# Which queue loads the transposed mem: SyncE's, between the first weights, or ScalarE's, ahead of everything

## The chip, the cores and the metric

The kernel runs on all eight cores of one Trainium2 chip. Each core computes 64 of the 512 output rows from inputs of its own in DRAM; nothing is sent between cores. The metric is device microseconds of the slowest core, and the median of three runs before the change is 543.56 us (542.32 to 544.45).

A core has five engines that run their own programs: TensorE (PE, whose weight loads are PEld), VectorE (DVE), ScalarE (ACT), GpSimd (POOL) and SyncE (SP). They meet through semaphores. SP, ACT and POOL can issue DMAs, each on a queue of its own; in the profile SP's queue is q1, ACT's is q10 and POOL's is q0. The transfers of all queues run on the core's 16 DMA engines.

## The reference

Two blocks in a row over x of 512 x 1024. The change lies in the loads of the first block's memory attention, so that part is shown whole; the rest is named.

```python
def mem_attn_branch(qc, mem, mem_norm_g, w_kv):      # mem: 256 x 1024
    mn = rmsnorm(mem, mem_norm_g)
    kv = mn @ w_kv                                   # 1024 x 1024
    km, vm = jnp.split(kv, 2, axis=-1)
    ...
    s = jnp.einsum('bshd,bmhd->bhsm', q, km) * (DH_C ** -0.5)
    p = jax.nn.softmax(s, axis=-1)
    return jnp.einsum('bhsm,bmhd->bshd', p, vm)

def first_block(x, mem, ...):
    h = rmsnorm(x, norm_g[l])
    proj = h @ w_in[l]
    # q, k, v, o, z_a, gates, u, z_b, qc, z_c
    # y_a = mlstm_branch * silu(z_a); y_b = pool_branch * silu(z_b); y_c = mem_attn_branch * silu(z_c)
    x = x + concat([y_a, y_b, y_c]) @ w_out[l]
    return rmsnorm(x, final_norm_g)
# second_block: input products, spatial gating, gated linear attention, feed-forward of 4096
```

## The kernel before

Products of the first block are made from pairs: every f32 operand is split into a high part (`..._hi`, rounded to fp32r, made on ACT by a copy) and a low remainder (`..._lo`, made on DVE as raw minus high), and PE makes three products of them (lines 629 to 631). So a block of weights goes through three hands: a DMA brings it to a raw buffer, ACT makes its high half, DVE its low half, and then PE may start.

Weights come in blocks of 1 MB, numbered by `block_list()`: 0 and 1 are the two halves of the key weights of mem (`km`), 2 and 3 the two halves of its value weights (`vm`), 4 and on the input weights. Blocks go to `RAW[n % 2]`, two buffers; block 2 has one of its own, `VM_RAW`. `load(n)` on SP waits until DVE's low part of block n - 2 is done (`w_lo`, so that the raw buffer is free) before it issues. SP runs strictly in order, so what stands behind a `load` waits with it.

The head of the program is what the change touches. The transposed mem `mem_t` (128 partitions x 8 chunks of 256 columns, 1 MB) is the other operand of the `km` product. It comes in three pieces: chunks 0-1 and 2-3 (256 KB each) and 4-7 (512 KB), with a semaphore each (`memt_in[0..2]`). SP issues them between the pieces of weight blocks 0 and 1 (lines 2545 and on in `block.sync`: `load_part` and `load_mem_t`, the DMAs themselves at L2527 and L2532). After them SP issues block 2 (L2546), the first two of the four 512 KB tiles of x (`load_x`, L2536), and then `load(3)` (L2517), the first that waits. Behind it stand the other two tiles of x, the thin weights and `load(4)`.

ACT issues two small loads of its own first (`load_constants`, L1364 and L1365): the vector columns (83 KB, `columns_in`), among them the gain by which mem is scaled, and the identity (64 KB, `ident_in`), which only PE's transposes and a later DVE step read. Then it loads its activation table and does one tiny activation, and goes through the pieces in this fixed order: high part of the first quarter of block 0 (L1606), wait for `columns_in`, mem chunks 0-1 (L1603), second quarter of block 0 (L1610), mem chunks 2-3, first half of block 1 (L1613), second half of block 0 (L1615), mem chunks 4-7, second half of block 1 (L1290), then block 2 (L1289, L1290). DVE makes the low parts in the same order (L1732 for weights, L2256 for mem).

PE starts with 36 matmuls of ones against ones on data that needs no load (`warm_up`, L731). Then it runs `km_part` five times: block 0 with chunks 0-1 (12 matmuls) and 2-3 (12), block 1 with chunks 0-3 (24), block 0 with chunks 4-7 (24), block 1 with chunks 4-7 (24). Then come blocks 2 and 3 against mem (48 matmuls), in the middle of block 3 the first 16 transposes of x (`turn_x`, L724), later the second 16, and from then on the input products.

Of the kernel before, what the change touches and what calls it, by code (L numbers as in the profile page):

```python
# [27 lines left out]
KC = D // P  # L28
# [95 lines left out]
def two_blocks(nc, a, out, m_spill):  # L124
# [10 lines left out]
    for n, (kind, name, (_, k0, k1, _, _)) in enumerate(block_list()):  # L135
        blocks.append((kind, name, a["w_blocks"][n].rearrange("p (k c) -> p k c", k=k1 - k0)))
    steps = {}
    for n, (_, name, _) in enumerate(blocks):
        steps.setdefault(name, []).append(n)
# [13 lines left out]
    def at(name, shape, offset, dt=f32):  # L153

        return nc.alloc_sbuf_tensor_at(name, shape, dt, offset=offset)

    def place(name, shape, dt=f32, size=4):

        n = int(np.prod(shape[1:])) * size
        t = at(name, shape, top[0], dt)  # L160
        top[0] += (n + 31) // 32 * 32
        return t
# [19 lines left out]
    VC = place("vector_columns_sb", [P, C_END])  # L182
# [45 lines left out]
    MEMT = at("mem_t", [P, KC, NMEM], A + 40 * K1)  # L228
# [114 lines left out]
    with ctx:  # L343
        bank = [ctx.enter_context(nc.psum_tensor(f"bank{b}", [P, 512], f32)) for b in range(8)]

        def sem(name):
            return ctx.enter_context(nc.semaphore(name))
# [12 lines left out]
        ident_in, columns_in, tables_in, thin_in, fg_in = (  # L360
            sem(s + "_in") for s in ("ident", "columns", "tables_and_masks", "thin", "final_g"))
# [7 lines left out]
        memt_in, mem_lo = [sem(f"mem_t_in{i}") for i in range(3)], sem("mem_t_lo")  # L369
# [175 lines left out]
        for i, (name, (_, k0, k1, c0, c1)) in enumerate(own_list()):  # L545
            own_blocks.setdefault(name, []).append((i, k0 % KC))
            streams.append(a["w_own"][i][:, 0:(k1 - k0) * (c1 - c0)].rearrange("p (k c) -> p k c", k=k1 - k0))
# [723 lines left out]
        def _(act):  # L1271
# [89 lines left out]

            def load_constants():

                act.dma_start(VC[:, :], a["vector_columns"]).then_inc(columns_in, 16)  # L1364
                act.dma_start(IDENT[:, :], a["c_ident"]).then_inc(ident_in, 16)  # L1365

            def mean_squares(dst, src, c, before=0):
# [181 lines left out]
            def w_out_operands():  # L1549
# [43 lines left out]
                key_weights_hi(3)  # L1593

            load_constants()
            act.wait_ge(ones_set, 1)
            act.activation(SSUM[:, 0:1], ONES[:, 0:1], ACT.Square)
# [913 lines left out]
        def _(sp):  # L2511
# [12 lines left out]
            def load_part(n, k0, k1, s):  # L2524

                c = slice(k0, k1)
                sp.dma_start(RAW[n][:, :].rearrange("p (k c) -> p k c", k=KC)[:, c, :], blocks[n][2][:, c, :]).then_inc(s, 16)  # L2527

            def load_mem_t(k0, k1, s):

                c = slice(k0, k1)
                sp.dma_start(MEMT[:, c, :], a["mem_t"].rearrange("p (k m) -> p k m", k=KC)[:, c, :]).then_inc(memt_in[s], 16)  # L2532

            def load_x(j):

                sp.dma_start(RES[:, j, :], a["x"][0, j * P:j * P + P, :]).then_inc(x_in[j], 16)  # L2536

            load_part(0, 0, 2, w0_loaded[0])
            load_mem_t(0, 2, 0)
            load_part(0, 2, 4, w0_loaded[1])  # L2540
            load_mem_t(2, 4, 1)
            load_part(1, 0, 4, w1_loaded)
            load_part(0, 4, 8, w_loaded[0])
            load_mem_t(4, 8, 2)
            load_part(1, 4, 8, w_loaded[1])
            sp.dma_start(four_chunks(VM_RAW), blocks[2][2]).then_inc(vm0_loaded, 16)  # L2546
            load_x(0)
# [161 lines left out]
```

## Time and profile before

| | |
|---|---|
| median of three runs | 543.56 us (542.32 to 544.45) |
| the profiled execution's own time | 541.26 us |
| its span on the slowest core (core 6) | 539.3 us |
| spans of the eight cores | 528.0 to 539.3 us |
| busy share on that core: PE, DVE, ACT | 96%, 58%, 42% |
| moved by DMA | 112.69 MB, 209 GB/s over the span |
| chain that ended last: PE, DMA | 82%, 11% |

The profiled execution took 2.3 us less than the median of the three runs, and 2.0 us of its own time lie outside the span. The page is of core 6. PE is busy nearly throughout, but its digits in the first slices are lower, and the DMA digits there are high: the head of the program waits for data, and the rest for PE.

### The profile page before, as it was taken

How to read it: one execution, taken by the hardware profiler on the slowest of the kernel's cores; microseconds unless marked ns; L12 is line 12 of the kernel's file. 1: busy time of each engine (PE TensorE's matmuls, PEld its weight loads, DVE VectorE, ACT ScalarE, POOL GpSimd, SP SyncE). 2: the span in 40 equal slices, each digit the busy share in tenths (PEclk: the TensorE clock that was granted, in tenths of full speed). 3: DMA queues.
4: the chain of work that ended last, by engine and by line, in shares of the span. 5: the costliest groups of instructions: out<-in, count | busy, mean ns of one | idle time of the engine just before them, and what ended most of it. 6: DMA issues, size and time to landing. Idle time of an engine off the chain costs nothing.

```text
span 539.1 us, 6830 instructions; the slowest of 8 cores (528.0 to 539.3 us)
## 1 busy us (share of the span) xinstructions
PE 515.6 (96%) x2769; PEld 382.3 (71%) x2769; DVE 311.4 (58%) x443; ACT 227.8 (42%) x301; POOL 36.0 (7%) x62
## 2 busy tenths in 40 slices
PE   6799999999999999999999999999999999999964
PEld 5786888888888888888888887863766945533321
DVE  2469767787877876677899768555248222300002
ACT  3577557547744316735355346455343210011000
POOL 0033101000000010000000102100001002000000
PEclk9999999999999999999999999999999999999998
DMA  7795677570422221320286667999949999999992
GB/s 187 223 336 223 164 285 188 95 218 3 154 80 79 78 79 33 111 94 23 103 273 193 115 225 239 329 349 324 338 136 311 306 318 337 306 362 337 343 382 84
DMA packets 14271, 112.69 MB, mean 209 GB/s; under 512 B 2076, under 2 KB 2908, under 8 KB 5536
## 3 DMA queue, kind: packets, MB, share of 16 engines
q1 hardware_dynamic: 12080, 101.21, 54.4%
q0 software_dynamic: 1792, 10.76, 10.0%
q8 instruction: 22, 0.36, 0.3%
q10 hardware_dynamic: 368, 0.28, 0.2%
q14 instruction: 9, 0.07, 0.1%
HBM read 111.98 MB, written 0.27 MB: 208 GB/s over the span
## 4 chain that ended last, share of the span: by engine, by line
PE 82%; DMA 11%; DVE 3%; SPq 1%; issue 1%; ACT 1%; POOL 0%; POOLq 0%; DVEq 0%
PE bank L629 19%; PE bank L631 19%; PE bank L630 19%; PE bank L1052 12%; DMA own_w<-in_w_own 6%; DMA w_raw_vm<-in_w_blocks 3%; PE bank L1131 3%; PE bank L724 2%; DMA w_raw<-in_w_blocks 2%; PE bank L840 2%; PE bank L1200 1%; SPq L2527 1%; DVE w_lo L1732 1%; PE bank L1087 1%; PE bank L1214 1%
## 5 line engine op out<-in xcount | busy, mean ns | idle before, releaser
L629 PE MATMUL bank<-act_t_hi,w_hi 128*128 128x512 f32 x224 | 88.0, 393 | 0.0
L631 PE MATMUL bank<-act_t_hi,w_lo 128*128 128x512 f32 x224 | 87.3, 390 | 0.0
L630 PE MATMUL bank<-act_t_lo,w_hi 128*128 128x512 f32 x224 | 87.2, 389 | 0.0
L1732 DVE TENSOR_TENSOR w_lo<-w_raw,w_hi 128x2048 fp32r<-128x2048 f32 (+2 forms) x25 | 46.4, 1864 | 34.5 <-ACT w_hi L1290 23.5
L631 PEld LDWEIGHTS bank<-act_t_hi,w_lo 128*128 128x128 f32 x224 | 42.0, 188 | 8.9
L630 PEld LDWEIGHTS bank<-act_t_lo,w_hi 128*128 128x128 f32 x224 | 42.1, 188 | 8.5
L629 PEld LDWEIGHTS bank<-act_t_hi,w_hi 128*128 128x128 f32 x224 | 42.1, 188 | 8.5
L2403 DVE BATCH_NORM_STATS2 bn<-bank 128x6 f32<-128x512 f32 x2 | 1.4, 700 | 70.0 <-PE bank L1052 70.0
L1290 ACT ACTIVATE w_hi<-w_raw 128x2048 fp32r<-128x2048 f32 (+1 forms) x19 | 33.7, 1773 | 8.4 <-PE bank L631 7.0
L1052 PE MATMUL bank<-own_w,hidden_t 128*64 128x512 f32 x128 | 28.7, 596 | 4.9 <-DMA own_w<-in_w_own 4.9
L1052 PE MATMUL bank<-own_w,h_t 128*64 128x512 f32 x128 | 28.1, 594 | 0.5 <-DVE h_t L2419 0.5
L1052 PE MATMUL bank<-own_w,x_t_chunk 128*64 128x512 f32 x128 | 28.3, 595 | 0.0
L629 PE MATMUL bank<-w_hi,y_left_hi 128*128 128x512 f32 x72 | 28.2, 392 | 0.0
L631 PE MATMUL bank<-w_hi,y_left_lo 128*128 128x512 f32 x72 | 28.1, 390 | 0.0
L630 PE MATMUL bank<-w_lo,y_left_hi 128*128 128x512 f32 x72 | 28.0, 389 | 0.0
L1052 PEld LDWEIGHTS bank<-own_w,hidden_t 128*64 128x64 f32 x128 | 8.9, 137 | 23.3 <-issue 17.3
L1884 DVE SCALAR_TENSOR_TENSOR qk<-bank,vector_columns_sb,qk 128x511 f32<-128x511 f32 (+2 forms) x24 | 17.9, 748 | 8.2 <-ACT qk L1480 7.6
L1052 PEld LDWEIGHTS bank<-own_w,h_t 128*64 128x64 f32 x128 | 9.8, 137 | 16.8 <-issue 16.2
L1052 PEld LDWEIGHTS bank<-own_w,x_t_chunk 128*64 128x64 f32 x128 | 8.8, 137 | 17.0 <-issue 17.0
L1712 ACT ACTIVATE relu_rows<-bank 128x512 f32<-128x512 f32 x4 | 2.4, 598 | 42.6 <-PE bank L1052 42.6
L1501 ACT ACTIVATE y_left_hi<-y 128x1024 fp32r<-128x1024 f32 x9 | 9.4, 1053 | 22.1 <-PE bank L631 16.7
L629 PE MATMUL bank<-act_t_hi,k_w_hi 128*128 128x256 f32 x64 | 18.6, 290 | 0.0
(395 smaller groups left out, 1106.4 us busy)
## 6 DMA issues: line engine op xcount, KB each, us to landing
own_w<-in_w_own SPq DMA_DIRECT2D x30, 2048.0 KB, 19.6
w_raw<-in_w_blocks SPq DMA_DIRECT2D x19, 1024.0 KB, 5.8
w_vo_sums<-in_vo_quadrants POOLq DMA_DIRECT2D x4, 1024.0 KB, 7.9
w_out_sums<-in_wo_quadrants POOLq DMA_DIRECT2D x4, 1024.0 KB, 9.2
own_w<-in_w_own SPq DMA_DIRECT2D x4, 1024.0 KB, 35.4
w_vo_sums<-in_vo_quadrants SPq DMA_DIRECT2D x3, 1024.0 KB, 6.0
residual<-in_x SPq DMA_DIRECT2D x4, 512.0 KB, 12.2
w_out_sums<-in_wo_quadrants SPq DMA_DIRECT2D x2, 1024.0 KB, 8.8
```

The source lines that it names most:

```text
L629: pe.matmul(dst, lh, rh, start=start, stop=False, skip_group_check=onto)
L630: pe.matmul(dst, lh, rl, start=False, stop=False, skip_group_check=onto)
L631: return pe.matmul(dst, ll, rh, start=False, stop=stop, skip_group_check=onto)
L724: last = pe.transpose(dst[:, tile_of(i)], src(i), IDENT[:, :])
L840: last = pe.matmul(dst[:, c:c + P + 1], PP[h % 2][:, w:w + P], V[:, i, h, :], start=i == 0, stop=i == j)
L1052: last = pe.matmul(dst[half(e), :], x, w[:, kk, 512 * e:512 * e + 512], start=fresh and k == 0, stop=bool(end) and k == KC - 1)
L1087: last = pe.matmul(dst[0:6 * THIN, :], LOW_W[:, k, :], x[:, k, :], start=k == 0 and x is TH, stop=k == KC - 1 and x is TL)
L1131: last = pe.matmul(dst[i][:, :], X1O[:, k, :], w[:, kk, 512 * i:512 * i + 512], start=False, stop=k == KC - 1)
L1290: act.activation(WH[slot_of(n)][:, c0:w], raw_of(n)[:, c0:w], ACT.Copy).then_inc(w_hi, 1)
L1501: act.activation(wo_left(x)[0][:, :, :], wo_left_of(x), ACT.Copy).then_inc(x_hi, 1)
L1732: return dve.tensor_tensor(dst, src, hi.bitcast(f32), ALU.subtract)
L1884: ins = dve.scalar_tensor_tensor(QK[:, c, back:S], b[:, 0:S - back], col(C_CW + 8 * (3 - back) + c), QK[:, c, back:S], ALU.mult, ALU.add)
```

## The change

The three `mem_t` pieces move from SP's program to ACT's. ACT issues, ahead of everything else: chunks 0-1, the vector columns, chunks 2-3, chunks 4-7, the identity. SP's list keeps the weights in the same order with nothing between them. Semaphores, destinations, sizes and all waits stay; PE's, DVE's and POOL's programs are the same row for row.

```diff
             def load_constants():
-                act.dma_start(VC[:, :], a["vector_columns"]).then_inc(columns_in, 16)
+                mem_t = a["mem_t"].rearrange("p (k m) -> p k m", k=KC)
+                for i, c in enumerate((slice(0, 2), slice(2, 4), slice(4, 8))):
+                    act.dma_start(MEMT[:, c, :], mem_t[:, c, :]).then_inc(memt_in[i], 16)
+                    if i == 0:
+                        act.dma_start(VC[:, :], a["vector_columns"]).then_inc(columns_in, 16)
                 act.dma_start(IDENT[:, :], a["c_ident"]).then_inc(ident_in, 16)
...
-            def load_mem_t(k0, k1, s):
...
             load_part(0, 0, 2, w0_loaded[0])
-            load_mem_t(0, 2, 0)
             load_part(0, 2, 4, w0_loaded[1])
-            load_mem_t(2, 4, 1)
             load_part(1, 0, 4, w1_loaded)
             load_part(0, 4, 8, w_loaded[0])
-            load_mem_t(4, 8, 2)
             load_part(1, 4, 8, w_loaded[1])
             sp.dma_start(four_chunks(VM_RAW), blocks[2][2]).then_inc(vm0_loaded, 16)
```

SP's program from its first DMA to block 4, before; `w_raw_49` and `w_raw_50` are the raw buffers of even and odd blocks, `residual` is x:

```order
L2527 DMA w_raw_49<-in_w_blocks 128x512
L2532 DMA mem_t<-in_mem_t 128x512
L2527 DMA w_raw_49<-in_w_blocks 128x512
L2532 DMA mem_t<-in_mem_t 128x512
L2527 DMA w_raw_50<-in_w_blocks 128x1024
L2527 DMA w_raw_49<-in_w_blocks 128x1024
L2532 DMA mem_t<-in_mem_t 128x1024
L2527 DMA w_raw_50<-in_w_blocks 128x1024
L2546 DMA w_raw_vm_140<-in_w_blocks 128x2048
L2536 DMA residual<-in_x 128x1024 x2
L2517 DMA w_raw_50<-in_w_blocks 128x2048
```

and the same stretch now:

```order
L2531 DMA w_raw_49<-in_w_blocks 128x512 x2
L2531 DMA w_raw_50<-in_w_blocks 128x1024
L2531 DMA w_raw_49<-in_w_blocks 128x1024
L2531 DMA w_raw_50<-in_w_blocks 128x1024
L2542 DMA w_raw_vm_140<-in_w_blocks 128x2048
L2535 DMA residual<-in_x 128x1024 x2
L2521 DMA w_raw_50<-in_w_blocks 128x2048
```

The three rows of `mem_t` are gone, nothing else changed places.

ACT's program from its first DMA to its first mem chunks, before:

```order
L1364 DMA vector_columns_sb<-in_vector_columns 128x166
L1365 DMA ident<-in_c_ident 128x128
L1597 ACT_TABLE_LOAD
L1597 ACTIVATE row_sum<-ones 128x1
L1606 ACTIVATE w_hi_53<-w_raw_49 128x512
L1603 ACTIVATE mem_t_hi<-mem_t,vector_columns_sb 128x256 x2
```

and now:

```order
L1366 DMA mem_t<-in_mem_t 128x512
L1368 DMA vector_columns_sb<-in_vector_columns 128x166
L1366 DMA mem_t<-in_mem_t 128x512
L1366 DMA mem_t<-in_mem_t 128x1024
L1369 DMA ident<-in_c_ident 128x128
L1601 ACT_TABLE_LOAD
L1601 ACTIVATE row_sum<-ones 128x1
L1610 ACTIVATE w_hi_53<-w_raw_49 128x512
L1607 ACTIVATE mem_t_hi<-mem_t,vector_columns_sb 128x256 x2
```

Three issues stand ahead of the table load that were not there, and the vector columns stand behind one piece of mem; ACT's order of work on the data is the same.

## Rows read from the trace of the kernel before

**Rows 1.** Cores: span, mean granted clock of TensorE; spans of all eight.
```profile
core 1: 530.0 us, clock 0.996
...
core 4: 539.1 us, clock 0.996
...
core 6: 539.3 us, clock 0.992
```
**Rows 2.** SP's queue, core 6: start, us of issue, line, out<-in, how many.
```profile
1.18 0.42 SPq L2532 DMA_DIRECT2D mem_t<-in_mem_t  x1
...
2.12 0.43 SPq L2532 DMA_DIRECT2D mem_t<-in_mem_t  x1
...
5.63 2.14 SPq L2532 DMA_DIRECT2D mem_t<-in_mem_t  x1
...
24.91 0.33 SPq L2517 DMA_DIRECT2D w_raw<-in_w_blocks  x1
```
**Rows 3.** Chain that ended last, core 6: start, us, what.
```profile
9.34 16.07 DMA w_raw_vm<-in_w_blocks
...
28.91 8.94 DMA w_raw<-in_w_blocks
```
**Rows 4.** ACT, core 6, in order of time: start, us, operation, wait before it.
```profile
6.69 0.63 ACT L1606 ACTIVATE w_hi<-w_raw 128x512 fp32r<-128x512 f32 x1 [3.53 <-DMA w_raw<-in_w_blocks]
9.06 0.91 ACT L1603 ACTIVATE mem_t_hi<-mem_t,vector_columns_sb 128x256 fp32r<-128x256 f32 x2 [1.74 <-DMA mem_t<-in_mem_t]
...
12.21 0.91 ACT L1603 ACTIVATE mem_t_hi<-mem_t,vector_columns_sb 128x256 fp32r<-128x256 f32 x2 [1.52 <-DMA mem_t<-in_mem_t]
13.48 1.06 ACT L1613 ACTIVATE w_hi<-w_raw 128x1024 fp32r<-128x1024 f32 x1 [0.36 <-DMA w_raw<-in_w_blocks]
15.91 1.06 ACT L1615 ACTIVATE w_hi<-w_raw 128x1024 fp32r<-128x1024 f32 x1 [1.38 <-DMA w_raw<-in_w_blocks]
19.14 1.71 ACT L1603 ACTIVATE mem_t_hi<-mem_t,vector_columns_sb 128x256 fp32r<-128x256 f32 x4 [2.17 <-DMA mem_t<-in_mem_t]
22.57 1.06 ACT L1290 ACTIVATE w_hi<-w_raw 128x1024 fp32r<-128x1024 f32 x1 [1.73 <-DMA w_raw<-in_w_blocks]
```
**Rows 5.** Stretches, core 6: us, busy by engine, PEclk, DMA share, GB/s.
```profile
3.00:4.50 1.50, 1.50 (x9) 1.50 (x8) 0.00 (x0) 0.16 (x1) 0.00 (x0) 1.00 0.85 158
4.50:6.00 1.50, 1.50 (x15) 1.50 (x14) 0.00 (x0) 0.00 (x0) 0.00 (x0) 1.00 1.08 124
...
15.00:18.00 3.00, 3.00 (x16) 3.00 (x15) 1.79 (x2) 1.06 (x1) 0.00 (x0) 0.50 0.92 199
18.00:21.00 3.00, 2.81 (x22) 2.63 (x21) 1.55 (x5) 1.71 (x4) 0.00 (x0) 0.94 0.97 270
```
**Rows 6.** The same view of core 1, same columns.
```profile
4.50:6.00 1.50, 1.50 (x16) 1.50 (x15) 0.00 (x0) 0.40 (x1) 0.00 (x0) 1.00 1.03 348
...
12.00:15.00 3.00, 3.00 (x27) 3.00 (x27) 2.92 (x6) 2.66 (x5) 0.00 (x0) 1.00 1.03 396
```
**Rows 7.** DMA issues of the first 25 us, core 6: KB, us to landing.
```profile
w_raw<-in_w_blocks SPq DMA_DIRECT2D x2, 256.0 KB, 7.2
mem_t<-in_mem_t SPq DMA_DIRECT2D x2, 256.0 KB, 8.9
...
vector_columns_sb<-in_vector_columns ACTq DMA_DIRECT2D x1, 83.0 KB, 6.1
```
**Rows 8.** DVE, core 6, in order of time, columns as in rows 4.
```profile
23.66 1.22 DVE L1732 TENSOR_TENSOR w_lo<-w_raw,w_hi 128x1024 fp32r<-128x1024 f32 x1 [2.30 <-ACT w_hi L1290]
```
**Rows 9.** PE, core 6, in order of time, columns as in rows 4.
```profile
10.23 0.36 PE L629 MATMUL bank<-mem_t_hi,w_hi 128*128 128x256 f32 x1 [3.21 <-DVE mem_t_lo L2256]
...
24.99 0.36 PE L629 MATMUL bank<-mem_t_hi,w_hi 128*128 128x256 f32 x1 [1.52 <-issue]
...
42.13 2.60 PE L724 MATMUL bank<-ident,x_normed 128*128 128x128 f32 x16 [1.31 <-DVE act_t_lo L2045]
```
**Rows 10.** Stretch of core 4, columns as in rows 5.
```profile
15.00:18.00 3.00, 2.21 (x19) 2.04 (x18) 1.92 (x2) 1.06 (x1) 0.00 (x0) 1.00 0.99 178
```

More of the change, by code:

```diff
@@ L2527, in load_part @@
                 sp.dma_start(RAW[n][:, :].rearrange("p (k c) -> p k c", k=KC)[:, c, :], blocks[n][2][:, c, :]).then_inc(s, 16)
-            def load_mem_t(k0, k1, s):
-                c = slice(k0, k1)
-                sp.dma_start(MEMT[:, c, :], a["mem_t"].rearrange("p (k m) -> p k m", k=KC)[:, c, :]).then_inc(memt_in[s], 16)
             def load_x(j):
```

## Prediction

> **What bounds the kernel now.** I read the cores first [rows 1]. All eight run the same program, yet core 1 ends 9.3 us before core 6, and the times lie in two groups (528.0 to 530.0 and 536.5 to 539.3 us). The metric is that of the slow group, so the change is worth what it does on a core like core 6.
>
> Next come the stretches of the head. On core 6 the DMA engines are busy for 0.85 to 1.08 of the time and move only 124 to 270 GB/s [rows 5]; core 1 moves 348 and 396 GB/s at the same share [rows 6]. So the head of a slow core is bound by how fast its 16 busy engines move bytes, and not by who asks for them. ACT's rows say the same: before every piece it waits for a DMA, from 0.36 to 3.53 us [rows 4].
>
> Then I asked which piece decides. The last pieces of weight blocks 0 and 1 and of mem land at 19.14 (mem chunks 4-7) and 22.57 us (second half of block 1) [rows 4]. After the latter come ACT's high half, 1.06 us, and DVE's low half, 23.66 to 24.88 [rows 8], and at that instant SP, which had waited, issues `load(3)` at 24.91 [rows 2]; PE, idle for 1.52 us, goes on at 24.99 [rows 9]. Behind `load(3)` stand two tiles of x and block 4, whose landing 8.94 us after its issue at 28.91 is on the chain [rows 3]. From 42.13 on, PE sets the time [rows 9]. So the landing at 22.57 is the event to follow: a shift of it goes nearly whole into the end, and a shift of anything before it does only if it grows past what waits there.
>
> **The change, part by part.** *Issue time.* SP loses three issues of 0.42, 0.43 and 2.14 us, 3.0 in all [rows 2]. The chain of waits does run through SP's issues up to block 2's at 9.34, which would put these 3.0 us on the path. But block 2 then takes 16.07 us to land [rows 3], with 3 MB of its own queue ahead of it, and the engines are busy all that while [rows 5]. An earlier issue only lengthens its stay in the queue: I take 0, and keep -3.0 as one end. The Trainium skill, "DMA: Bandwidth & Descriptors", section "Issuing engines are not separate DMA queues", says that DMAs of all engines run on the same 16 DMA engines and that issuing from several saves only the sequencer's issue time. By that rule the gain could be at most these 3.0 us; the busy shares agree with its first half.
>
> *Bytes.* What has to land before block 1's low half can be made does not change: 2 MB of weights, 1 MB of mem, 83 KB of vector columns. Even with the mem pieces on another queue ACT handles them before L1290, so the bytes ahead of the event are the same under any sharing. At the same rate it stays at 22.5 us. The rate is the unknown. Two queues at work are seen only early, with the two small loads: core 6 then moved 158 and 124 GB/s, against 199 and 270 later with one queue [rows 5]. But core 1 moved 348 with both at work [rows 6], so the low rate does not come with the second queue. If two queues cost that much, the stretch in which both work would be slower: between the landings at 6.69 and 19.14 core 6 moved 2.37 MB in 12.45 us, 190 GB/s by the sizes of its pieces [rows 4]; at 141, the mean of the two early stretches, it takes 16.8, some 4.3 us more. If two queues drew more, at most the 1 MB of mem would come for nothing: 1 MB / 235 GB/s = 4.5 us less (235 is the mean of 199 and 270). I take 0, since the engines show no idle share to give, and keep both ends.
>
> *Order of landing.* This does change. The first weight piece (256 KB) and the vector columns (83 KB) were issued together on two queues and landed after 7.2 (median of two pieces) and 6.1 us [rows 7], though one has three times the bytes: the queues take turns by pieces of a row, of which every transfer here has 128, rather than by bytes. (The Trainium skill, same page, section "Queues, rings and completion order", says that each DMA engine goes round the queues at packet granularity, which fits.) So I pair the lists: first weights with mem 0-1, second with the vector columns, then block 1's half with mem 2-3, block 0's half with mem 4-7, block 1's second half with the identity. To turn bytes into times I use before's landings, with the bytes ahead of each: 0.34 MB at 6.69, 0.66 at 9.06, 1.17 at 12.21, 1.68 at 13.48, 2.19 at 15.91, 2.71 at 19.14, 3.22 at 22.57 [rows 4]. Then the first weights and mem 0-1 land at 0.51 MB, about 8.0; the vector columns at 0.85, about 10; block 1's half and mem 2-3 at 1.62, about 13.3; block 0's half and mem 4-7 at 2.64, about 18.7; block 1's second half with all 3.22 MB at 22.5. So mem 0-1 is held by the vector columns and is some 0.9 us later than 9.06, mem 2-3 is 1.1 later, block 0's second half 2.8 later, mem 4-7 0.4 earlier.
>
> *Does it fit under 22.5?* ACT has 1.06 us (block 0's half) and 1.71 us (four chunks) from 18.7 on, done at 21.5, a microsecond before the event. DVE is done with its share at some 22.7, before L1732 at 23.66. PE then runs 24 matmuls on chunks 4-7; at 0.11 us each (27 in 3.0 us at the full clock [rows 6]) from 21.5 they end at about 24.2, before 24.99. So all the later pieces are hidden under the same landing.
>
> *ACT's own issues.* Five instead of two, ahead of the table load. At SP's short price (0.43) ACT is free 1.3 us later; at SP's long price for the later ones (2.14 [rows 2]) it is free by about 6. With the table load and the first activation that is still before or at the first landing at 8.0. I take 0; this is cover of 3.53 us before L1606 [rows 4], and were it gone, the rest of the order has waits of 0.36 to 2.17 in it to catch up.
>
> **Sum.** 0 + 0 + 0 against a profiled execution of 541.26 us with a span of 539.3; the median of the runs is 543.56, 2.3 above it, and the forecast stands on that: **543.5 us**.
>
> **The rivals.**
> *Faster: the issue time or the second queue does count.* If SP's 3.0 us moved block 2 and x forward, or the two queues drew a better share on the slow cores, the time is 543.5 - 3.0 = 540.5 (at the far end, -4.5, 539.0). For it: the chain runs through SP's issues, and the slow cores do move less than core 1, so there is room in the chip. Against: the busy share of 0.92 to 1.08, the 16.07 us of block 2 in the queue, and that `load(3)` waits for DVE, not for SP's list.
>
> *Slower: TensorE's clock.* On core 6 the granted clock is 0.50 (1.2 of 2.4 GHz) at 15 to 18 us, and back by 21 [rows 5]; core 4 keeps the full clock there [rows 10], and both end at 539 [rows 1], so one such stretch costs nothing. Before it fell, PE had stood idle for 3.21 us ahead of its first mem product [rows 9]. The new order starts PE's second product 1.1 us later and its third as late, so PE is idle more, and the low clock may come on all slow cores and last past 25 us. A matmul then takes 0.19 (16 in 3.0 us) and not 0.11 us; the 48 on chunks 4-7 take 3.8 us more, of which PE's gap of 1.31 before the second transposes [rows 9] takes up a part: +2.5, and up to +5 if the next product (48 longer matmuls) is slow in part as well. I price it at +3.5: 547.0. It decides from the point at which the low clock lasts beyond about 28 us. [...]
>
> *The change does nothing that it says.* ACT's issues are held up so far that mem comes as late as before or later. As long as mem 4-7 lands before 20 us this is 543.5 again, and in the same case.
>
> **How the numbers follow.** No change 0.77, faster rival 0.13, slower rival 0.10. A difference of under 0.5% (2.7 us) is about what a measurement of this kernel can tell from none; the faster rival at -3.0 lies just outside of it and the slower at +3.5 too, so these are also the chances of faster, same and slower. The range takes in the spread of the runs before (-1.2 and +0.9), the end of -3.0 and the lower end of the clock's price (+2.5), a little wider on either side: 540.3 to 546.5. The far ends of the sharing, -4.5 and +4.3, stay out, since each needs an extreme share over the whole stretch.
>
> **What would show it.** On the slow cores of the changed kernel: L1290's counterpart still starts at 22 to 23 us and SP's next issue at 24.5 to 25.3; DMA share in 3 to 21 us about 0.9 to 1.0 at the same GB/s; the first mem chunks at ACT at about 10, the four last at about 19.5 to 20; core 1 still some 9 us faster than core 6. I am wrong if L1290 starts at 20 or earlier (the second queue or the issue time counted), or if the clock is 0.50 beyond 28 us and the second transposes start after 44.

## The result, and the profile after

The changed kernel takes 549.63 us (median of six runs, 547.73 to 550.96) against 544.61 us (542.32 to 544.96) for the kernel before in the runs beside it: a ratio of 1.010 with an interval of 1.008 to 1.012. That is 1% slower, about 5 us. The forecast was 543.5 us, no change, with a range up to 546.5: the time lies above it.

The profiled execution of the changed kernel took 550.92 us. It lies at the upper end of its six, and that of before (541.26) below all six of its own, so the two profiles differ by 9.7 us where the ratio says 5; a second profile of the changed kernel (below) took 545.73 us. PE's first mem product waits for the identity in both, only the size of the loss varies. Some executions of this program, whichever the kernel, are some per cent longer with a lower clock on some cores; the ratios leave them out, and the rows of experiments 1 and 2 are of cores whose clock was not lowered.

Cores, to be set beside [rows 1] (span, mean granted clock of TensorE):

```profile
core 0: 537.3 us, clock 0.988
core 1: 548.9 us, clock 0.977
...
core 3: 548.8 us, clock 0.982
...
core 6: 547.5 us, clock 0.974
```

There are still two groups of cores, but both have moved: the quick one was at 528.0 to 530.0 us and is at 537.3 to 539.5, the slow one was at 536.5 to 539.3 and is at 545.4 to 548.9. So whatever was added is on every core and costs 9 to 10 us there in this profile. The slowest core is core 1, and all rows that follow are of it unless another is named.

PE, in order of time (start, duration, instruction, in brackets the idle time ahead and what ended it); the answers to [rows 9]:

```profile
23.66 0.58 PE L629 MATMUL bank<-mem_t_hi,w_hi 128*128 128x256 f32 x1 [16.31 <-DMA ident<-in_c_ident]
24.04 0.41 PE L630 MATMUL bank<-mem_t_lo,w_hi 128*128 128x256 f32 x1
...
37.60 0.28 PE L631 MATMUL bank<-mem_t_hi,w_lo 128*128 128x256 f32 x1
37.78 0.47 PE L629 MATMUL bank<-w_hi,mem_t_hi 128*128 128x512 f32 x1
...
50.56 2.25 PE L724 MATMUL bank<-ident,x_normed 128*128 128x128 f32 x16
52.56 0.47 PE L629 MATMUL bank<-act_t_hi,w_hi 128*128 128x512 f32 x1
```

Here is the answer. Before, PE's first mem product started at 10.23 us after 3.21 us of waiting for DVE. Now it starts at 23.66 us after 16.31 us of waiting, and what ended the wait is the identity, a 64 KB load that this product doesn't use. The five `km` parts, which had been spread over 10 to 28 us as their data came, now run in one piece: the first of their 96 products starts at 23.66, the last at 37.60. The first input product (`act_t_hi`) comes at 52.56; before, on core 6, it came at

```profile
44.49 0.47 PE L629 MATMUL bank<-act_t_hi,w_hi 128*128 128x512 f32 x1
```

That is 8.1 us earlier. From there to the end the changed kernel takes 548.9 - 52.56 = 496.3 us and the kernel before 539.3 - 44.49 = 494.8, so 8.1 of the 9.6 us between these two cores lie in the head. The other 1.5 us lie at the very end, where the chain of the kernel before runs through a last load (`own_w`, weights of the second block):

```profile
496.46 33.85 DMA own_w<-in_w_own
```

On core 1 of the changed kernel this load starts at 504.56, again 8.1 us later, and takes 35.31 us.

The chain that ended last now runs through the identity (start, length, what), where in [rows 3] it ran through block 2 and block 4:

```profile
4.81 18.81 DMA ident<-in_c_ident
23.66 0.58 PE bank L629
```

The waits of the first 60 us, longest first (engine, line, what it waited for: total, times, longest), show who stands behind PE:

```profile
PE bank L629 <- DMA ident<-in_c_ident: 16.3, 1, 16.3
...
ACT k_mem L1475 <- PE bank L631: 12.1, 2, 11.0
```

ACT's rows, the answers to [rows 4]:

```profile
1.66 3.12 ACTq L1366 DMA_DIRECT2D mem_t<-in_mem_t  x2
4.81 2.09 ACTq L1369 DMA_DIRECT2D ident<-in_c_ident  x1
6.93 1.28 ACT L1601 ACT_TABLE_LOAD   x1 [6.93 <-issue]
8.38 0.63 ACT L1610 ACTIVATE w_hi<-w_raw 128x512 fp32r<-128x512 f32 x1
...
10.30 0.91 ACT L1607 ACTIVATE mem_t_hi<-mem_t,vector_columns_sb 128x256 fp32r<-128x256 f32 x2 [1.30 <-DMA vector_columns_sb<-in_vector_columns]
...
13.82 0.91 ACT L1607 ACTIVATE mem_t_hi<-mem_t,vector_columns_sb 128x256 fp32r<-128x256 f32 x2 [2.10 <-DMA mem_t<-in_mem_t]
...
17.75 1.06 ACT L1619 ACTIVATE w_hi<-w_raw 128x1024 fp32r<-128x1024 f32 x1 [2.07 <-DMA w_raw<-in_w_blocks]
...
19.91 1.70 ACT L1607 ACTIVATE mem_t_hi<-mem_t,vector_columns_sb 128x256 fp32r<-128x256 f32 x4 [1.11 <-DMA mem_t<-in_mem_t]
21.53 1.04 ACT L1290 ACTIVATE w_hi<-w_raw 128x1024 fp32r<-128x1024 f32 x1
...
33.60 0.39 ACT L1475 ACTIVATE k_mem<-bank 128x256 f32<-128x256 f32 x1 [11.04 <-PE bank L631]
...
35.33 1.05 ACT L1289 ACTIVATE w_hi<-w_raw_vm 128x1024 fp32r<-128x1024 f32 x1
```

Up to 21.53 us everything on ACT is about where it was: the last mem chunks at 19.91 (19.14 before), the second half of block 1 at 21.53 (22.57). Then ACT has to copy a finished `km` tile out of PE's bank (L1475), which stands in its order ahead of the high half of block 2 (L1289), and waits 11.04 us for it. PE itself waits for nothing from its first `km` product to its first input product, on any core of this profile, so the late block 2 and what follows it stay hidden behind PE's own work.

SP's issues, the answers to [rows 2]:

```profile
0.74 5.28 SPq L2531 DMA_DIRECT2D w_raw<-in_w_blocks  x5
...
23.85 0.33 SPq L2521 DMA_DIRECT2D w_raw<-in_w_blocks  x1
...
38.80 0.33 SPq L2521 DMA_DIRECT2D w_raw<-in_w_blocks  x1
```

`load(3)` is issued at 23.85, 1.1 us earlier than before. `load(4)`, which needs block 2 to have passed through ACT and DVE, goes out at 38.80 and not at 28.91.

The stretches (us, then busy time of PE, PEld, DVE, ACT, POOL, then granted clock, DMA share, GB/s), to be set beside [rows 5]:

```profile
18.00:21.00 3.00, 0.00 (x0) 0.00 (x0) 1.77 (x3) 1.89 (x4) 0.00 (x0) 0.50 0.93 328
...
24.00:27.00 3.00, 3.00 (x15) 3.00 (x15) 0.00 (x0) 0.00 (x0) 0.00 (x0) 0.50 0.80 266
...
30.00:33.00 3.00, 3.00 (x27) 3.00 (x26) 0.00 (x0) 0.00 (x0) 0.00 (x0) 1.00 0.36 137
```

At 18 to 21 us the DMA engines are at work (0.93) and PE does nothing at all; when it does start, the clock is at 0.50 (1.2 GHz) and 3 us hold 15 matmuls, where at full clock (2.4 GHz) they hold 27.

Last, the loads of the first 25 us (KB of each, median us from issue to landing), to be set beside [rows 7]:

```profile
mem_t<-in_mem_t ACTq DMA_DIRECT2D x2, 256.0 KB, 10.3
...
mem_t<-in_mem_t ACTq DMA_DIRECT2D x1, 512.0 KB, 17.8
vector_columns_sb<-in_vector_columns ACTq DMA_DIRECT2D x1, 83.0 KB, 9.1
ident<-in_c_ident ACTq DMA_DIRECT2D x1, 64.0 KB, 18.8
```

On the slowest core before, the identity took 8.0 us:

```profile
ident<-in_c_ident ACTq DMA_DIRECT2D x1, 64.0 KB, 8.0
```

It is the smallest load of the list and it now takes longest, since 1.1 MB of its own queue stand ahead of it and the queue shares the engines with SP's.

The wait itself is in the code of both kernels. PE's first mem product comes right behind a call of `turn_x` with an empty list of chunks, which transposes nothing but still waits. PE's order up to there is the same in both programs, with what each row waits for:

```
L731 MATMUL bank<-ones 128x128 [waits ones_set]
L731 MATMUL bank<-ones 128x128 x17
L629 MATMUL bank<-mem_t_hi,w_hi_53 128x256 [waits mem_t_lo,w_block0_to_4_early_parts_lo,ident_in]
```

### The profile page after: what moved, and what is told of

Its sections match the earlier page's. It is cut to its first block, busy times and chain, and to the rows that moved or that the text cites. A ratio compares the mean times of both kernels' runs of the same rounds, so it can differ in the third digit from the quotient of the medians.

```text
span 548.8 us, 6830 instructions; the slowest of 8 cores (537.3 to 548.9 us)
## 1 busy us (share of the span) xinstructions
PE 515.3 (94%) x2769; PEld 383.6 (70%) x2769; DVE 311.1 (57%) x443; ACT 227.4 (41%) x301; POOL 36.7 (7%) x62
## 4 chain that ended last, share of the span: by engine, by line
PE 86%; DMA 10%; DVE 2%; ACTq 1%; issue 1%; ACT 0%; POOL 0%; POOLq 0%; DVEq 0%
PE bank L629 20%; PE bank L631 20%; PE bank L630 20%; PE bank L1052 12%; DMA own_w<-in_w_own 7%; DMA ident<-in_c_ident 3%; PE bank L1131 3%; PE bank L724 2%; PE bank L840 2%; PE bank L1200 1%; PE bank L1087 1%; PE bank L1214 1%; PE bank L1109 1%; ACTq L1366 1%; PE bank L1144 1%
## 5 line engine op out<-in xcount | busy, mean ns | idle before, releaser
L629 PE MATMUL bank<-mem_t_hi,w_hi 128*128 128x256 f32 x32 | 10.3, 321 | 15.9 <-DMA ident<-in_c_ident 15.9
L1888 DVE SCALAR_TENSOR_TENSOR qk<-bank,vector_columns_sb,qk 128x511 f32<-128x511 f32 (+2 forms) x24 | 17.9, 747 | 8.0 <-ACT qk L1484 7.4
```

The costliest lines, as they stand in the source:

```text
L629: pe.matmul(dst, lh, rh, start=start, stop=False, skip_group_check=onto)
L1888: ins = dve.scalar_tensor_tensor(QK[:, c, back:S], b[:, 0:S - back], col(C_CW + 8 * (3 - back) + c), QK[:, c, back:S], ALU.mult, ALU.add)
```

## The experiments

The theory after the result: the loss is the wait on the identity ahead of PE's first mem product, now that the identity lands last. The rivals: the late mem pieces, the second queue or ACT's issues cost the time, and the identity is only the last of them to land; or TensorE's low clock costs it, whatever brought it about.

**1. The wait taken to where the identity is used.** The changed kernel, with the wait only in calls that transpose something:

```diff
             def turn_x(chunks):
-                pe.wait_ge(ident_in, 16)
+                if chunks: pe.wait_ge(ident_in, 16)
                 for c in chunks:
```

> The changed kernel, but TensorE waits for the identity only where it has transposes to make (chunks 0-3 of x), no longer ahead of its first mem product. The identity is still last on ScalarE's queue. Theory A (TensorE's first mem product stood waiting for the identity, which landed at 13.7 us on a fast and 23.6 us on a slow core): the loss goes, 544.6 us as before, within 1.5 us; first mem product at 10 to 13 us on slow cores. Theory B (two queues at work slow the loads of the head themselves): the loss stays, 549 to 550. Theory C (TensorE's low clock by itself, since mem's later pieces come late): less than half of the loss goes, 547 to 549.

Measured against before: 0.9985, interval 0.9965 to 1.0005. The whole loss is gone. The identity still lands late, on core 7

```profile
ident<-in_c_ident ACTq DMA_DIRECT2D x1, 64.0 KB, 17.7
```

after its issue, but PE no longer cares; what ends its wait is DVE's first mem part, as in [rows 9]:

```profile
10.44 0.35 PE L629 MATMUL bank<-mem_t_hi,w_hi 128*128 128x256 f32 x1 [3.41 <-DVE mem_t_lo L2260]
```

So neither the late landing by itself nor any other part of the new order costs time that a measurement can tell (the interval leaves up to 0.05% of loss); the wait on it does.

**2. The small loads first.** The wait stays, and ACT issues the vector columns and the identity ahead of all mem:

```diff
+                act.dma_start(VC[:, :], a["vector_columns"]).then_inc(columns_in, 16)
+                act.dma_start(IDENT[:, :], a["c_ident"]).then_inc(ident_in, 16)
                 for i, c in enumerate((slice(0, 2), slice(2, 4), slice(4, 8))):
                     act.dma_start(MEMT[:, c, :], mem_t[:, c, :]).then_inc(memt_in[i], 16)
-                    if i == 0:
-                        act.dma_start(VC[:, :], a["vector_columns"]).then_inc(columns_in, 16)
-                act.dma_start(IDENT[:, :], a["c_ident"]).then_inc(ident_in, 16)
```

> The changed kernel with another order on ScalarE's queue: vector columns, identity, then the three mem pieces. The wait on TensorE stays where it was. Theory A (the wait for the identity): 544.6 within 1.5 us, as the identity lands by about 9 us on a slow core. Theory B (two queues slow the loads): 549 to 550, as mem is still on ScalarE's queue. Theory C (low clock alone): 546 to 549.

Measured: 1.0014, interval 0.9994 to 1.0034. On core 6 the identity landed 6.7 us after its issue and PE again waited for DVE:

```profile
12.62 0.55 PE L629 MATMUL bank<-mem_t_hi,w_hi 128*128 128x256 f32 x1 [4.76 <-DVE mem_t_lo L2259]
```

The first mem product is 2.4 us later than before (10.23), yet the last `km` product of this core starts at 26.53, no later than the 27.82 of core 6 before: the work behind it has that much cover. At the end no loss is told from the scatter, though the interval leaves up to 0.3%. Mem on ACT's queue, with the wait in its old place, is thus at most a small part of the loss as long as the identity goes first.

**3. The identity late, and nothing else.** The kernel before, with mem on SP's queue as it was, and only the identity moved: SP issues it behind the last piece of block 1.

```diff
                 act.dma_start(VC[:, :], a["vector_columns"]).then_inc(columns_in, 16)
-                act.dma_start(IDENT[:, :], a["c_ident"]).then_inc(ident_in, 16)
...
             load_part(1, 4, 8, w_loaded[1])
+            sp.dma_start(IDENT[:, :], a["c_ident"]).then_inc(ident_in, 16)
```

> The kernel before, with one thing changed: the identity is issued by SyncE behind the last piece of weight block 1, and not by ScalarE at the start. Mem stays on SyncE's queue between the weights. Theory A: the late identity alone costs what the change cost, 549 to 551, with the first mem product at 21 to 24 us on slow cores. Theory B (two queues at work): no loss, 544.6, since mem has not moved.

Measured: 1.0093, interval 1.0074 to 1.0112. The change's loss is there without the change. Core 0:

```profile
22.24 0.58 PE L629 MATMUL bank<-mem_t_hi,w_hi 128*128 128x256 f32 x1 [14.09 <-DMA ident<-in_c_ident]
```

Its span is 545.2 us. With experiments 1 and 2 this settles the cause from both sides: the loss goes when either the wait or the lateness is taken out, and comes when the lateness alone is put in.

**4. A longer warm-up, to keep the clock up.** The rival "TensorE's clock" had been right about one thing, the 0.50 well past 25 us. To see what of the loss is the clock's, PE gets more warm-up products:

```diff
-WARM_UP = 18
+WARM_UP = 60
```

> The changed kernel with 60 warm-up products of ones in place of 18, so that TensorE is busy to about 20 us (18 took 6.0) and its clock has less reason to fall while it waits for the identity. Theory A with the clock as its smaller part: the start stays at 23.6 us on slow cores, but the 28 or so mem products that ran at half clock take 0.12 and not 0.21 us, so some 2.5 us come back: 547. Theory C (the clock is the whole loss): 544.6. If the clock had no part: 549.6.

Measured: 1.0117, interval 1.0093 to 1.0141, no gain where about 2.5 us were expected. The run met its aim on a part of the cores only: each added step of the count took about 0.24 us, the warm-up ended at 16 to 17 us, and on cores 0, 3 and 4, three of the four cores that load slowly, PE then stood idle for 4.6 to 5.7 us. Core 3:

```profile
22.79 0.58 PE L629 MATMUL bank<-mem_t_hi,w_hi 128*128 128x256 f32 x1 [5.69 <-DMA ident<-in_c_ident]
```

The product still takes 0.58 us and not 0.36, so the clock was low as before on these three. On core 6, the fourth of them, the identity came at 19.16, the product took 0.38 us and the 96 `km` products 11.5 us in place of 13.0 to 14.0. Mixed like this, the run gives no price of the clock at the end.

**5. The changed kernel again**, beside experiments 6 to 8 on the same chip.

> The changed kernel as it is, on the same chip as the next three, to compare them with: 1.010 times the kernel before, as measured already.

Measured: 546.84 us, ratio 1.0099, interval 1.0080 to 1.0118. The loss was found again at the same size. Here PE's first mem product started at 17.9 to 22.5 us on the slow cores, and on the quick ones at 15.3 to 16.0. But the four slow cores end within 0.2 us of each other (543.4 to 543.6), though their heads differ by 3.6 us: core 3 has its first input product at 46.68, core 5 at 50.24. The last load of `own_w` evens them out: it starts at 498.67 on core 3 and takes 35.92 us, at 502.22 on core 5 and takes 32.16, and lands at 534.3 to 534.6 on all four. So a microsecond in the head isn't always a microsecond at the end.

**6. A warm-up that lasts until the identity is there.** The same edit with 88.

> The changed kernel with 88 warm-up products, enough (0.24 us each beyond the first 18) to keep TensorE busy to 24 us, when the identity has landed on every core. With 60 it fell idle at 17 us and its clock fell at 19.8 on slow cores. If the low clock is a part of the loss: the 96 mem products take 11.4 us and not 13.5, and the slow cores gain some 2 us on the changed kernel, ratio 1.006 to 1.007. If the wait alone decides: 1.010. If the clock were all of it: 1.000.

Measured: 1.0142, interval 1.0103 to 1.0181. Now the clock was full through the head, as core 2 shows:

```profile
24.00:27.00 3.00, 3.00 (x27) 3.00 (x27) 0.00 (x0) 0.00 (x0) 0.00 (x0) 1.00 0.67 224
```

From the start of the first to the start of the last, the 96 `km` products took 11.5 us on every core, against 13.0 to 14.0 in the profile of the changed kernel: the low clock is worth about 2 us of the stretch. But the warm-up itself now ran to 22 us and more on all cores, also where the identity had been there since 13.6 us (core 0):

```profile
23.59 0.36 PE L629 MATMUL bank<-mem_t_hi,w_hi 128*128 128x256 f32 x1
```

So what it gave back it took away, and the time didn't fall, where 1.006 to 1.007 had been expected. The clock's 2 us are shown for the stretch, not for the end.

**7. The kernel before without the early wait.** The edit of experiment 1 made to the kernel before.

> The kernel before, with TensorE's wait for the identity taken from ahead of its first mem product to its first transposes. Theory A says that this wait cost nothing before, as the identity landed at 9.2 us and the first mem product had its data at 10.2: 1.000, within 0.2%. If it had a price there too: 0.995 to 0.998.

Measured: 1.0007, interval 0.9996 to 1.0018. In the kernel before the wait cost nothing that a measurement can tell, since the identity landed about a microsecond ahead of PE's other operand (9.2 us on core 6, where PE went on at 10.23). This is why no row of its trace names the identity ahead of a mem product: a wait that never came last leaves no line.

**8. The change with the early wait gone and the vector columns first.** This is the version in which the change has the best chance: no wait on the identity in the head, and the columns, which ACT waited 1.30 us for, ahead of mem. Against the changed kernel:

```diff
-                pe.wait_ge(ident_in, 16)
+                if chunks: pe.wait_ge(ident_in, 16)
...
+                act.dma_start(VC[:, :], a["vector_columns"]).then_inc(columns_in, 16)
                 for i, c in enumerate((slice(0, 2), slice(2, 4), slice(4, 8))):
                     act.dma_start(MEMT[:, c, :], mem_t[:, c, :]).then_inc(memt_in[i], 16)
-                    if i == 0:
-                        act.dma_start(VC[:, :], a["vector_columns"]).then_inc(columns_in, 16)
                 act.dma_start(IDENT[:, :], a["c_ident"]).then_inc(ident_in, 16)
```

> The queue move alone, with no wait in its way: vector columns, the three mem pieces and the identity on ScalarE's queue, and TensorE waits for the identity only at its transposes. Theory A: no more than 0.5% from the kernel before, 0.997 to 1.003. If SyncE's earlier issue or the second queue is worth what the faster rival said: 0.992 to 0.995. If two queues slow the loads: 1.005 or more.

Measured: 541.13 us, ratio 0.9981, interval 0.9965 to 0.9997. Core 3 is of the slow group. Its PE has the first mem product where it was, and then, in SP's rows, `load(3)` is issued at 22.84 (on the four slow cores at 22.84 to 23.37, before at 23.52 to 24.91, the last of these in [rows 2]):

```profile
10.10 0.36 PE L629 MATMUL bank<-mem_t_hi,w_hi 128*128 128x256 f32 x1 [3.18 <-DVE mem_t_lo L2259]
```

```profile
22.84 0.33 SPq L2520 DMA_DIRECT2D w_raw<-in_w_blocks  x1
```

**9. The identity one place earlier.** If lateness is the cause, less of it should cost less. The changed kernel, wait kept, the identity ahead of the last mem piece (512 KB):

```diff
                         act.dma_start(VC[:, :], a["vector_columns"]).then_inc(columns_in, 16)
-                act.dma_start(IDENT[:, :], a["c_ident"]).then_inc(ident_in, 16)
+                    if i == 1:
+                        act.dma_start(IDENT[:, :], a["c_ident"]).then_inc(ident_in, 16)
```

> The changed kernel with the identity one place earlier on ScalarE's queue, ahead of the last mem piece (512 KB), and TensorE's early wait kept. By pairing the two queues it lands with the second half of weight block 0's turn, at 13 to 16 us on slow cores. Theory A with its cover: the 96 mem products start there and take 13.5 us, to 27 to 29.5, where the kernel before ended them at 27.5; the input products start some 15 us after that end or when the fourth block has landed (44.5 us before), whichever is later. So the loss is all but gone: 1.000 to 1.003. If any lateness of the identity cost its whole length (5 us later than before): 1.009.

Measured: 1.0035, interval 1.0016 to 1.0054, between no loss and the full 1.0%, and a little above the 1.000 to 1.003 expected. On core 5, the slowest with 542.4 us:

```profile
19.13 0.58 PE L629 MATMUL bank<-mem_t_hi,w_hi 128*128 128x256 f32 x1 [12.25 <-DMA ident<-in_c_ident]
```

The identity came later on the slow cores than I had expected (17.1 to 19.1 us and not 13 to 16), but on the whole earlier than in the two profiles of the changed kernel (20.5 to 23.6 and 17.9 to 22.5), and the loss fell with it.

**10. Experiment 8 again**, on another chip.

> The queue move alone once more (vector columns, mem, identity on ScalarE's queue, no early wait), to see whether the small gain of the first time (0.9981) stands: 0.996 to 1.000 if it does, 1.000 and above if it was scatter.

Measured: 0.9995, interval 0.9976 to 1.0013. The small gain of experiment 8 was not found again; no version here beats the kernel before by more than a measurement can tell.

## Why the prediction was wrong, and where it was right

**The step that failed** is the last item of "Order of landing", and "Does it fit under 22.5?" which was built on it. The identity was put at 22.5 us, paired with the second half of block 1, and that landing was forecast fairly: 20.5 to 23.6 us on the slow cores, 17.9 to 22.5 in the second profile. The price of it was wrong. "So all the later pieces are hidden under the same landing" counts the identity among the pieces that nobody needs before 24.99, on the belief that only PE's transposes and a later DVE step read it. Who reads it is not the question; who waits for it is, and PE's first mem product does. So the step should have read: PE's 96 products can't start before 22.5, and instead of 24 of them all stand behind the landing.

With that, the forecast landing and two stretches of the changed kernel's trace come near the result. The landing at 22.5, 96 products of which some are at half clock (13.9 us on core 1, 37.60 - 23.66), then PE's own work up to the first input product (52.56 - 37.60, 15.0 us): 51.4, against 44.49 before. That is +6.9 us by an estimate after the fact, where the runs beside each other give +5.0 and the two profiles 9.7. How much of a delay in the head reaches the end varies, as experiment 5 shows.

**Behind the head.** The prediction let PE set the time from 42.13 on, so that a shift goes "nearly whole into the end". PE's own work does carry it on for some 450 us (the 8.1 us are still 8.1 at the start of the last `own_w` load), but then the chain runs through this load, nearly to the end, and it took from 32.16 to 35.92 us on the slow cores of one execution.

**What hides and what doesn't.** The delay of the `km` end is 9.8 us on the slowest cores (37.60 against 27.8). Of that 8.1 reach the first input product. The other 1.7 is slack that PE had before between the two, its gap of 1.31 us in [rows 9] among it. Experiment 2 shows the same from the small side: 2.4 us of delay of the first product did not delay the last one, since before the later `km` parts waited for later loads anyway.

**Issue time: right as far as the runs tell.** SP's earlier issues gave nothing at the end that stands out of the scatter. Experiment 1, the change without its wait, is 0.9985 with 1 inside the interval. The bound of 0.9965 leaves at most 1.9 us of the 3.0 that the faster rival asked for.

**Bytes: no price at the end, though the landing moved.** The DMA share stays at 0.93 at 18 to 21 us, and the last piece of block 1 is on ACT at 21.53 (22.57 before). That is a microsecond earlier and was not foreseen; it shows in `load(3)` at 23.85, where 24.5 to 25.3 was forecast. It is no accident of one core: in experiment 8 this piece is on ACT at 20.5 to 20.9 us on the four slow cores, where the kernel before has 21.2 to 22.6, and in the second profile of the changed kernel two slow cores have it at 16.84 and 18.21, past the prediction's own sign "20 or earlier". So the faster rival was right about this landing by a microsecond or more, but in experiments 1, 8 and 10 this did not reach the end by more than a measurement can tell.

**Order of landing, for the rest: right within a microsecond or so on core 1.** Mem 0-1 with the vector columns at 10.30 (forecast about 10), mem 2-3 at 13.82 (13.3), block 0's second half at 17.75 (18.7), mem 4-7 at 19.91 (18.7). On core 5 the same pieces came up to 2.3 us earlier than forecast. Pairing the two queues row by row gave the order, but paired pieces didn't land together: mem 4-7 came 2.2 us behind its partner on core 1, and in experiment 9 the pairing put the identity at 13 to 16 us and it came at 17.1 to 19.1. The Trainium skill, "DMA: Bandwidth & Descriptors", section "Queues, rings and completion order", has each engine go round its queues in turn; the order of the landings here agrees with that, their times only roughly. Two queues aren't needed for a late identity, though: in experiment 3 it stood at the end of SP's queue and PE went on at 21.2 to 22.2 us on the slow cores.

**ACT's own issues: close.** They held ACT to 6.93 us (about 6 was forecast), and the first high half started at 8.38. Its row names no DMA, so on core 1 ACT itself and not the landing held it, by some tenths; the wait of 1.30 us for the vector columns behind it takes that up.

**The rivals.** The slower one came true in its sign and its sign only. It named what would show it, a clock of 0.50 beyond 28 us and the second transposes after 44; on core 6 the second transposes came at 49.8 us and on core 1 at 50.56, and the clock was 0.50 past 29 us on core 1 (to about 27 on cores 3 and 6). But the clock is a consequence: PE idled for 16.31 us because it waited for the identity, and where experiment 6 kept it busy up to its products the clock stayed at 1.00. Experiment 6 prices the clock at about 2 us of the stretch, and experiment 1 removes the whole loss by moving the wait alone. These 2 us are a part of what the wait brings about, and what they are worth at the end stays open. The rival's steps of 0.19 and 0.11 us per matmul were also a little short: on core 1 the products follow each other by 0.21 us at half clock (24.04, 24.25) and by 0.12 at full (15 of them from 29.45 to 31.25).

**What could have told it beforehand.** Two things that were at hand. The order of PE's program, printed with the semaphores that each row waits for, names `ident_in` at the first mem product. And the code of `turn_x` has its wait outside of the loop. The trace could not: the wait never came last, so its row in [rows 9] is put down to DVE.

## What to carry to other kernels

When a load is put behind others, list everyone who waits on its semaphore, not everyone who reads its data, and take the list from the program: a wait that was always satisfied has no row in a trace, and it is there all the same. A small load at the end of a long queue landed here when the queue did (18.8 us after its issue with 1.1 MB ahead of it, 6.7 with 83 KB), so what is waited for first should be issued first, however small (1.0093 for its lateness alone, 1.0014 with it in front). Put a wait where its data are used; here that costs nothing that a measurement can tell (1.0007), and with it the two orders of loads that were tried no longer cost any (0.9985; 0.9981 and 0.9995).

## What was not expected of the hardware

In each of the three profiles named here one core of each pair loads more slowly in the head, and which one changes from run to run. Cores 2 and 3, and 6 and 7, of the changed kernel from 9 to 15 us (in this order, columns as in the stretches above):

```profile
9.00:15.00 6.00, 0.00 (x0) 0.00 (x0) 2.69 (x4) 3.69 (x7) 0.00 (x0) 0.75 0.98 370
...
9.00:15.00 6.00, 0.00 (x0) 0.00 (x0) 2.85 (x6) 2.88 (x7) 0.00 (x0) 0.64 1.03 289
...
9.00:15.00 6.00, 0.00 (x0) 0.00 (x0) 2.89 (x6) 2.70 (x6) 0.00 (x0) 0.64 1.00 268
...
9.00:15.00 6.00, 0.00 (x0) 0.00 (x0) 3.76 (x6) 4.76 (x9) 0.00 (x0) 0.84 1.02 377
```

The DMA share is the same, the GB/s are not. In the profile of before the slower cores of the pairs (0,1), (2,3), (4,5), (6,7) were 0, 3, 4 and 6, in that of the changed kernel 1, 3, 5 and 6, in experiment 7 cores 0, 2, 4 and 7. They are the slow group of [rows 1], and the prediction's whole head is theirs. Why one of two is slower was not tried.

The time of an issue isn't fixed, and it doesn't go by bytes: before, ACT issued the same identity, as the second of its loads, in 0.45 us, while now, as the fifth, it took 2.09 us on core 1 (the row at 4.81) and the 512 KB piece ahead of it 2.64. On the four quick cores of the same execution the identity's issue took 0.55 to 0.88 us, on the other four 1.24 to 2.09. That issues wait for a queue that is behind would fit this, but was not tried. ACT's table load stands behind them and started at 6.93 us on core 1, 1.67 before.
